# Six of the output projection's slabs asked for behind the last head's values, in a decoder layer on eight cores

**Profiler page.** How to read it: one execution, slowest core, us unless ns; L and a number is a source line. 1 busy time by engine, 2 the same in 40 slices (tenths; PEclk the granted TensorE clock), 3 DMA queues, 4 the chain that set the end, 5 groups by cost and what they waited for, 6 DMA issues and landing times. The chain is left out here.

```text
span 593.9 us, 10982 instructions; the slowest of 8 cores (588.0 to 593.9 us)
## 1 busy us (share of the span) xinstructions
PE 569.1 (96%) x4246; PEld 541.7 (91%) x4246; DVE 349.7 (59%) x602; ACT 308.5 (52%) x498; POOL 267.2 (45%) x161
## 2 busy tenths in 40 slices
PE   6999999999999999999979989999999999999995
PEld 5889799799998998888979989999999999999995
DVE  2785675365615726776787855587555545554554
ACT  4827144044142525077957777587555455555533
POOL 5451030030007869176644462788655655565401
PEclk9999999999999999998989999999999999999997
DMA  8675532633656798999969970484945534654001
GB/s 222 210 213 178 177 142 107 177 115 135 175 216 142 173 232 212 227 278 214 217 166 211 274 145 3 151 296 149 299 183 206 210 142 182 213 185 165 7 2 71
DMA packets 50844, 104.23 MB, mean 176 GB/s; under 512 B 5532, under 2 KB 25660, under 8 KB 50652
## 3 DMA queue, kind: packets, MB, share of 16 engines
q1 hardware_dynamic: 50504, 103.26, 60.4%
q10 hardware_dynamic: 288, 0.27, 0.1%
HBM read 84.32 MB, written 19.19 MB: 174 GB/s over the span
## 5 line engine op out<-in xcount | busy, mean ns | idle before, releaser
L207 POOL TENSOR_TENSOR w_lo<-w_raw,w_hi 128x1024 fp32r<-128x1024 f32 (+1 forms) x69 | 167.5, 2438 | 139.6 <-ACT w_hi L200 124.1
L200 ACT ACTIVATE w_hi<-w_raw 128x1024 fp32r<-128x1024 f32 (+1 forms) x72 | 75.2, 1057 | 49.9 <-PE psum L86 40.6
L84 PE MATMUL psum<-h_hi,w_hi 128*128 128x258 f32 x352 | 99.9, 284 | 0.0
L85 PE MATMUL psum<-h_lo,w_hi 128*128 128x258 f32 x352 | 99.4, 282 | 0.0
L86 PE MATMUL psum<-h_hi,w_lo 128*128 128x258 f32 x352 | 99.0, 281 | 0.0
L1076 POOL TENSOR_TENSOR p_lo<-p_sb,p_hi 128x516 fp32r<-128x516 f32 x37 | 49.0, 1329 | 55.4 <-ACT p_hi L1221 55.2
L84 PE MATMUL psum<-w_hi,x_hi 128*128 128x260 f32 x256 | 72.8, 284 | 0.6 <-DVE w_lo L398 0.6
L86 PE MATMUL psum<-w_hi,x_lo 128*128 128x260 f32 x256 | 72.3, 283 | 0.0
L85 PE MATMUL psum<-w_lo,x_hi 128*128 128x260 f32 x256 | 72.2, 282 | 0.0
L85 PEld LDWEIGHTS psum<-h_lo,w_hi 128*128 128x128 f32 x352 | 66.7, 189 | 0.0
L86 PEld LDWEIGHTS psum<-h_hi,w_lo 128*128 128x128 f32 x352 | 66.3, 188 | 0.0
(11 more groups left out here) (201 smaller groups left out, 1522.7 us busy)
## 6 DMA issues: line engine op xcount, KB each, us to landing
w_raw<-in_w_up SPq DMA_DIRECT2D x44, 512.0 KB, 5.8
dn_raw<-in_w_down SPq DMA_DIRECT2D x22, 512.0 KB, 4.2
v_d<-v_st SPq DMA_DIRECT2D x16, 512.0 KB, 2.9
w_raw<-in_w_own SPq DMA_DIRECT2D x16, 512.0 KB, 7.6
v_h<-v_d SPq DMA_DIRECT2D x8, 1024.0 KB, 10.2
x_raw<-in_x_chunks SPq DMA_DIRECT2D x15, 512.0 KB, 8.8
k_hi_d<-k_hi SPq DMA_DIRECT2D x16, 256.0 KB, 2.7
k_lo_d<-k_lo SPq DMA_DIRECT2D x16, 256.0 KB, 3.2
```

What stands on the lines that cost most here:

```text
L84: nc.tensor.matmul(out, l_hi, r_hi, start=start and n == 0, stop=False)
L85: nc.tensor.matmul(out, l_hi, r_lo, start=False, stop=False)
L200: self.nc.scalar.activation(hi, raw, ACT.Copy).then_inc(self.hi_ready, 1)
L207: self.nc.gpsimd.tensor_tensor(lo, raw, hi.bitcast(F32), ALU.subtract).then_inc(self.split, 1)
```

**Old kernel.**

| | us |
|---|---|
| median of 3 runs (lowest, highest) | 596.26 (593.21, 599.81) |
| the profiled execution's own time | 595.6 |
| its span, slowest core (core 2) | 593.9 |
| spans of cores 0 to 7 | 588.3, 593.0, 593.9, 591.3, 588.0, 590.7, 592.8, 590.4 |
| TensorE busy, slowest core | 569.1 (96%) |
| VectorE, ScalarE, GpSimd busy | 349.7, 308.5, 267.2 |

**Reference program.**

```python
z = rmsnorm(x, g_mix) @ w_in                      # D_MODEL 1024, SEQ 2048
y_conv = gb * causal_dwconv(gc * xc, w_conv)
y_attn = fox_attention(q, k, v, log_f)            # logit = q.k/8 + F[t] - F[s], F = cumsum(log f)
mix = concat([rmsnorm(y_conv, g_conv_out), rmsnorm(y_attn, g_attn_out)])
x = x + mix @ w_o
u = causal_dwconv(rmsnorm(x, g_ffn) @ w_up, w_ffn_conv)
a, g = u[..., :D_FF], u[..., D_FF:]
x = x + (silu(g) * a) @ w_down
return rmsnorm(x, g_final)
```

**Change tried.** Of the six slabs 16 to 21 that were asked for ahead of the loop over heads, only three (16 to 18) still are. The other three, and the three (22 to 24) that were asked for in the loop's pass `h == HEADS - 3`, ahead of the last head's wide keys, are asked for behind the loop, whose last transfer is the last head's values.

```diff
+    O_FIRST = 3
...
-            for n in range(FIRST_O, FIRST_O + RAW):
+            for n in range(FIRST_O, FIRST_O + O_FIRST):
                 slabs.load(sp, KV_SLABS + n)
             for h in range(HEADS - 1):
                 if h + KEYS < HEADS:
...
                     load_values(h + 1)
                 if h + KEYS < HEADS:
                     load_half(h + KEYS, 1)
-                if h == HEADS - 3:
-                    for n in own_slabs[-len(SLAB_SLOTS):]:
-                        slabs.load(sp, KV_SLABS + n + RAW)
                 if h + 2 < HEADS:
                     load_wide(h + 2)
+            for n in range(FIRST_O + O_FIRST, FIRST_O + RAW):
+                slabs.load(sp, KV_SLABS + n)
+            for n in own_slabs[-len(SLAB_SLOTS):]:
+                slabs.load(sp, KV_SLABS + n + RAW)
```

**After the run.** New time over old: 0.9937, so faster.

The changed kernel takes 592.46 us (median of 20 runs), the kernel before 596.07 us in the same 20 pairings: a ratio of 0.9937, 95% interval 0.9915 to 0.9958, or 3.6 us less. Runs in a slower state, with the cores of a die held at a low clock for example, are left out of every ratio; here it is one run of 646.74 us, and the others lie between 590.91 and 594.70 us, those of before between 592.23 and 600.52 us.

What follows compares the result with a forecast made beforehand. TensorE was taken to bound attention except where it waits for transfers. Waits and lower clock summed to 6.6 us on the slowest core; other cores limited the gain to about 4.6 us, 596.26 to 591.5 us, range 587.5 to 594.5.

Steps and rivals of the forecast that it cites:

- The cause: In attention, slabs queued ahead of head 3's and head 7's keys make TensorE wait 1.4 and 2.0 us; both waits go.
- The rival: At the output projection's start, 3 MB still moving (some 15 us) holds TensorE 8 to 10 us: 602 us, chance 0.05.
- the sum on core 2: Attention on the slowest core: 1.4 + 2.0 us of waits and 1.5 + 1.7 of lower clock, 6.6 us, to near 587.
- 1.5 + 1.7 us of clock: Time lost to granted clocks of 0.81 over 272 to 280 us and 0.72 over 352 to 358 us.
- The step from core 2 to the metric: Core 6 falls to about 589.3 us, core 4 at 588.0 bounds the gain; the slowest span falls about 4.6 us.

Runs made afterwards that it cites:

- the first three experiments: Changed kernel with slabs 22-24 put back, 0.9987; kernel before with only slabs 22-24 moved, 0.9967; changed kernel with SyncE's buffer waits for slabs 19-21 put back, 0.9945.

**Why the prediction was right, and where its sum was off.**

The prediction was 591.5 us with a range of 587.5 to 594.5 us; measured were 592.46 us, with a gain of 3.6 us where 4.6 were forecast.

The cause was named rightly: the kernel is faster because two waits of TensorE for transfers are gone. The prediction said that these waits, for the gate rows that close head 3's first-score loads and head 7's wide loads, come from slabs of 512 KB that stand ahead of them in the one queue, and that both go. In the kernel before, six of eight cores waited 1.31 to 2.23 us for head 3's row and five waited 0.26 to 1.96 us for head 7's; with the change none waits for either. With the three early slabs alone moved, head 3's wait went and head 7's stayed on two cores (0.86 and 1.17 us); with the three late ones alone moved, head 7's went and head 3's stayed on five (up to 3.82 us). Attention shortened in the mean of the cores by 1.29 and 1.26 us, and by 2.33 us with both. On the slowest core's time the early part alone, at a ratio of 0.9987 (0.9960 to 1.0013), cannot be told from no change.

For head 3's keys it is the bytes. With three requests of 16 KB left where the slabs of 512 KB had stood, SyncE was held 8.6 to 11.7 us by the six requests, beside 8.0 to 10.5 before, asked for head 3's keys as late as before, and still no core waited; the time was 592.3 us. The Trainium skill's page DMA: Bandwidth & Descriptors, in Two DMAs through the same engine are not ordered, says that the descriptors of one queue of a DMA engine start in order. The runs agree with that: head 3's keys, asked for behind full slabs, came 1.3 to 2.2 us late on six cores. For head 7's keys the bytes are argued and not shown by a run of their own: in the kernel before, on the two cores that waited longest, SyncE had issued the slabs and then waited 1.6 and 2.0 us for TensorE's scores before it asked for the keys, so issuing the slabs held nothing there.

The rival, that six slabs behind the last values would still be moving when the output projection begins, did not happen. They were asked for from 342.6 to 346.9 us on core 2, the queue moved 368 GB/s over 346 to 352 us and 212 over 352 to 358 us, and the output projection's first product waited 0.3 us, at 362.9 us, as it did before. The rival's price was near (some 15 us for the 3 MB; the last slab landed at 358.9 us, 16.3 us after the first request), but the output projection began 20.3 us after that request.

The step that failed is the sum on core 2: 1.4 + 2.0 us of waits and 1.5 + 1.7 us of clock, 6.6 us, with TensorE's other work unchanged and transfers as all that it waits for. Core 2's attention went from 132.42 to 127.32 us, 5.1 us less, as did its span. The waits were worth what was said. The clock was not. It won 3.4 us where the two waits had been (the sum had left out 0.03 x 8 = 0.2 us over 264 to 272 us), but the granted clock over 296 to 306 us went from 0.83 to 0.66, which is 1.7 us lost (0.17 x 10). That stretch lies behind a wait of 3.5 us for VectorE's running maximum that stands in both kernels and that the prediction did not name. TensorE's waits for this maximum came to 6.95 us on core 2 before, more than those for transfers, and grew to 7.63 us: the one behind GpSimd's split of slab 17 went from 0.27 to 0.94 us. So 3.4 us of waits and 3.4 of clock were won, 0.7 and 1.7 given back: 4.4 by this account beside 5.1 measured, with 0.7 us unexplained. Why the clock stayed low for longer over 296 to 306 us is not shown.

The step from core 2 to the metric, a limit set by the other cores, missed as well, as it took the spans of one profile as fixed. Core 6, forecast at 589.3 us, came to 589.6, and core 4 stayed at 588.0. But core 3 entered attention at 237.8 us where it had entered at 234.7, which made it the slowest, at 591.1 us. Over 26 runs of the kernel before, taken beside the first three experiments, core 4's span lay between 585.0 and 595.1 us, and each of the eight cores was the slowest at least once. In those runs the mean span of a core was 590.3 us and that of the slowest 593.9; over 19 runs of the changed kernel they were 588.8 and 590.8. So of the 3 us or so by which the slowest fell, 1.5 are a shorter span of every core in the mean, and the rest is that the cores lie closer together. That a forecast through cores 6 and 4 came within 1.0 us of the time is in part luck.

The wait of 3.5 us comes where GpSimd splits slab 18 (slot 23); on some cores it is shorter, 2.2 us. Core 4 had the short form before (2.24 us) and the long one after (3.47 us), and its attention was 1.3 us longer. Of this wait the cause is shown: VectorE's subtraction there is held up by GpSimd. With GpSimd's split of slab 18 moved one slot ahead, beside the change, the wait was gone from there on all cores, for one of some 1.5 us on GpSimd on seven and one of 2.22 us at the split of slab 17 on core 6; attention was 2.60 us shorter still in the mean and the time was 589.99 us. Why six cores of eight had the long form after and four before is not settled. With three requests of 16 KB ahead of head 3's keys, where no core waits for either row, three cores waited 3 us or more there, so one profile of each kernel is too few to call it more than chance.

**What to carry to other kernels.**

Weights that are fetched ahead share the queue with what is needed next: count the bytes that stand ahead of the transfer with the nearest deadline, and put those with time to spare behind it, into a stretch whose rows show the queue empty. A wait that differs from core to core (here 1.3 to 2.2 us on six, none on two) adds to the spread between cores, and the slowest core pays for it: in the profiles the spread of attention fell from 7.1 to 2.2 us. Before adding up what removed waits give back, list every other wait of the engine: here a wait of 3.5 us for VectorE stayed, and on core 2 half of what the clock had won was lost behind it. And do not take a core's span in one profile as a bound: core 4's went from 585.0 to 595.1 us over 26 runs of one kernel.

**What the runs showed of the hardware.**

A VectorE subtraction, 0.69 us at its shortest, took 4.06 us when it began 0.12 us after a GpSimd subtraction of 2.40 us, and ended only after GpSimd's next one of 1.29 us; on another core it came in after the first, took 2.82 us, and GpSimd's next one took 1.73 instead of 1.29. The Trainium skill's page SBUF — State Buffer, in SBUF: two separate sides, calls the ports shared by VectorE and GpSimd an exclusive lock, held for the whole instruction while the other blocks. The traces agree, and show that the one that waits is not always next.

Asking for three transfers of 128 rows held SyncE about as long with 128 bytes a row as with 4 KB a row: 8.6 to 11.7 us for six requests with three small ones, 8.0 to 10.5 for six full ones. Most of either is the first request, a full slab in both: 5.5 to 7.7 us.

The granted clock did not fall behind every wait. Before the change it stayed at 1.00 over 346 to 358 us on the cores that waited 0.3 to 0.7 us for head 7's row, and fell to 0.72 over 352 to 358 us on the two that waited 1.78 and 1.96 us; with the three early slabs alone moved it stayed at 1.00 over 346 to 364 us after waits of 0.86 and 1.17 us. For head 3's row core 7 waited 1.31 us before the change and kept 1.00 over 264 to 280 us.
